# Four projections by seven products of quarter sums in place of eight

### What does this kernel compute?

```
x = x + mix                    # mix ends in y @ w_out: (512 x 1024) @ (1024 x 1024), once per layer
x = x + cross_attn(rmsnorm(x, g_xattn[i]), ...)
x = x + mlp(rmsnorm(x, g_mlp[i]), w_up[i], w_down[i])
def mlp(h, w_up, w_down):
    return jnp.square(jax.nn.relu(h @ w_up)) @ w_down     # (512 x 4096) @ (4096 x 1024), once per layer
```

### What does the change do?

The four projections are computed by quarters: the rows of the weights (and the features of the activations) are split into an upper and a lower half, the output columns into a left and a right half, and a pair of token tiles into its two tiles. Of the eight products of quarters, seven remain, of sums and differences of quarters. A bank of PSUM holds each of the seven sums over all steps, and is added to one, two, three or four of the quarters of x at the end. Two token tiles make a pass, so there are two passes, and the weights are loaded in each.

A step is a group of 2 MB: two row blocks from the upper half of the rows, two from the lower, all 1024 columns (`halves` lays the array out so on the host, 16 KB in a row for each partition). VectorE forms four sums of the step's activations (`sum_rows`) and overwrites three quarters of the weights in the ring slot, and the fourth, by differences (`mix_weights`), after the products that need them as they were. The cross attentions, the up projections and the third layer's output are as before.

```diff
+    def split(w):
+        for _ in range(2):
+            for j in range(w.shape[0]):
+                out.append((w[j].rearrange("p (k n) -> p k n", k=4), 4, D))
...
-            blocks(t["w_out_e"][0])
+            split(t["w_out_e"][0])
...
+class Folded:
+    BANK_OF = {"a11": 0, "a12": 1, "s4": 2, "s2": 3, "s1": 4, "s3": 5, "a22": 6}
+    ADDS = {"a11": ((0, 0), (0, 1), (1, 0), (1, 1)), "a12": ((0, 0),), "s4": ((0, 1),), "s2": ((0, 1), (1, 1), (1, 0)),
+            "s1": ((0, 1), (1, 1)), "s3": ((1, 1), (1, 0)), "a22": ((1, 0),)}
+    EARLY, LATE, LAST = ("a11", "a12", "s4"), ("s1", "s3", "s2", "a22"), ("s2", "s1", "s3", "a22")
...
+    def product(self, j, name, a, b):
+        bank = self.g.psum[:, self.BANK_OF[name], :]
+        for k in range(2):
+            mm = self.g.nc.tensor.matmul(bank, a[:, k, :], b[:, k, :], start=(j % self.per == 0 and k == 0),
+                                         stop=(j % self.per == self.per - 1 and k == 1))
+        return mm
+    def early(self, pe, j):
...
+        pe.wait_ge(g.landed[gi % RING], 16 * (gi // RING + 1))
+        if j == self.per:
+            pe.wait_ge(*self.added.at(self.freed["a11"]))
+        self.product(j, "a11", self.rows(j, 0, 0), self.quarter(j, 0, 0)).then_inc(self.early_done.up(), 1)
...
+        pe.wait_ge(*self.summed.at(4 * j + 4))
...
+        self.product(j, "s4", self.sums[:, j % 2, 3], self.quarter(j, 1, 1)).then_inc(self.early_done.up(), 1)
+    def late(self, pe, j, names):
+        s = self.sums[:, j % 2]
+        for name in names:
+            if j == self.per:
+                pe.wait_ge(*self.added.at(self.freed[name]))
+            if name == "s1":
+                pe.wait_ge(*self.mixed.at(4 * j + 1))
+                self.product(j, name, s[:, 0], self.quarter(j, 0, 0)).then_inc(self.late_done.up(), 1)
...
+    def sum_rows(self, dve, j):
+        v, s = self.g.nc.vector, self.sums[:, j % 2]
+        if j >= 2:
+            dve.wait_ge(self.g.tiles_done, self.base + j - 1)
+        v.tensor_tensor(s[:, 0], self.rows(j, 0, 1), self.rows(j, 1, 1), ALU.add).then_inc(self.summed.up(), 1)
...
+    def mix_weights(self, dve, j):
...
+        dve.wait_ge(*self.early_done.at(3 * j + 1))
+        v.tensor_tensor(b11, b12, b11, ALU.subtract).then_inc(self.mixed.up(), 1)
+        dve.wait_ge(*self.early_done.at(3 * j + 3))
...
+        v.tensor_tensor(b12, b22, b12, ALU.subtract).then_inc(self.mixed.up(), 1)
...
+def fold_and_turn(g, act, gain, per, scale=None):
...
+                for j in range(fold.n):
+                    fold.early(pe, j)
+                    if j:
+                        fold.late(pe, j - 1, fold.LAST if j == per else fold.LATE)
+                    if per > 4 and per + 2 <= j < per + 6:
+                        unit(j - per - 2)
+                for i in range(3):
+                    if per <= 4:
+                        unit(i)
+                    fold.late(pe, fold.n - 1, fold.LAST[i:i + 1])
+                if per <= 4:
+                    unit(3)
+                pe.wait_ge(*moved_a.at(4))
+                turn(2, 0, 7)
+                turn(2, 1, 0)
+                fold.late(pe, fold.n - 1, fold.LAST[3:])
+                turn(3, 0, 1)
+                turn(3, 1, 2)
...
+                for j in range(fold.n):
+                    if j == per:
+                        fold.add(dve, 0, fold.LAST[:3], scale)
+                        fold.sum_rows(dve, j + 1)
+                        fold.add(dve, 0, fold.LAST[3:], scale)
+                    if j == per - 1:
+                        fold.add(dve, 0, fold.EARLY, scale)
+                    fold.mix_weights(dve, j)
+                    if j not in (0, per, fold.n - 1):
+                        fold.sum_rows(dve, j + 1)
...
-        add_and_turn(g, u, col(g, "g_mix", 1), kgroups=4, scaled=True)
+        fold_and_turn(g, u, col(g, "g_mix", 1), FF // P // 4, g.rstd2)
```

`unit(n)` turns half a tile of pass 0 into bank 7 and first waits until ScalarE has moved the half before it. `per` is the number of steps in a pass, 8 for an MLP and 2 for a mixer. In `second_inputs` the same steps run, the first two tiles are turned between steps of pass 1, and the end becomes:

```diff
+            fold.late(pe, fold.n - 1, fold.LAST)
+            pe.wait_ge(*moved_a.at(4))
+            queries(0)
+            turn(2, 0, 7)
+            turn(2, 1, 0)
+            queries(1)
+            turn(3, 0, 1)
+            turn(3, 1, 2)
+            queries(2)
+            queries(3)
```

More of the change, by code:

```diff
@@ L140, in weight_plan @@
                 add(t["w_in_o"][0], c, c + BANK)
-            blocks(t["w_out_o"][0])
+            split(t["w_out_o"][0])
         blocks(t["wq_x"][l])
@@ L144, in weight_plan @@
         blocks(t["w_up"][l])
-        for c in range(0, D, BANK):
-            for k in range(0, FF // P, KD):
-                add(t["w_down"][l], c, c + BANK, k, k + KD)
+        split(t["w_down"][l])
     for c0, c1 in ((1040, 1552), (0, 512), (512, 1024), (1552, 2064), (2064, 2576)):
@@ L1911, with second_inputs @@
 ARENA = 20148
-def second_inputs(g, u, mod, aq, head_sums, square, diag, st):
+def second_inputs(g, u, mod, aq, head_sums, square, diag, st, sums):
     nc = g.nc
[L1917 to L1924, removed]
+    per = FF // P // 4
+    fold = Folded(g, u, per, sums)
+    aq_base, aq_group = g.tiles, g.taken
+    g.tiles += NT
+    g.done_at.append(g.tiles)
+    g.taken += 1
     columns, columns_read, gates, gates_v, gates_a = (g.counter(n) for n in (
         "columns", "columns_read", "gates", "gates_v", "gates_a"))
-    added, squared, scaled, turned, moved_v, moved_a, aq_squared, aq_read = (g.counter(n) for n in (
-        "added", "squared", "scaled", "turned", "moved_v", "moved_a", "aq_squared", "aq_read"))
+    squared, scaled, turned, moved_v, moved_a, aq_squared, aq_read = (g.counter(n) for n in (
+        "squared", "scaled", "turned", "moved_v", "moved_a", "aq_squared", "aq_read"))
     parts = (0, 1, 3, 4)
@@ L1953, in _, with turn @@
                                  stop=True).then_inc(gates.up(), 1)
-            def turn(t):
+            def turn(t, half, bank):
                 pe.wait_ge(*scaled.at(t + 1))
-                if t >= 2:
-                    pe.wait_ge(*moved_v.at(t - 1))
-                    pe.wait_ge(*moved_a.at(t - 1))
-                for k in range(KD):
-                    mm = nc.tensor.matmul(g.psum[:, 2 * (t % 2) + k // 4, (k % 4) * P:(k % 4) * P + P],
-                                          g.x[:, t, k * P:k * P + P], diag[:, t, :], start=True, stop=True)
-                mm.then_inc(turned.up(), 1)
@@ L1965, in _ @@
[L1965 to L1992, removed]
+                for k in range(4):
+                    ka = 4 * half + k
+                    mm = nc.tensor.matmul(g.psum[:, bank, k * P:k * P + P], g.x[:, t, ka * P:ka * P + P], diag[:, t, :],
+                                          start=True, stop=True)
@@ new lines, in turn, with queries @@
+                mm.then_inc(turned.up(), 1)
+            def queries(m):
+                w = g.slot(aq_group, KD, BANK)
+                if m == 0:
+                    pe.wait_ge(g.landed[aq_group % RING], 16 * (aq_group // RING + 1))
+                pe.wait_ge(*fold.added.at(fold.all + fold.freed[fold.LAST[m]]))
+                if m >= 2:
+                    pe.wait_ge(*moved_v.at(m - 1))
+                    pe.wait_ge(*moved_a.at(m + 3))
+                for k in range(KD):
+                    mm = nc.tensor.matmul(g.psum[:, 3 + m, :], g.hT[:, k, m * P:m * P + P], w[:, k, :], start=(k == 0),
@@ L1993, in _ @@
                                           stop=(k == KD - 1))
                 mm.then_inc(g.tiles_done, 1)
-                if m == 0:
-                    turn(NT - 1)
+            for j in range(fold.n):
+                fold.early(pe, j)
+                if j == 1:
+                    pe.wait_ge(*gates_v.at(2))
+                    pe.wait_ge(*gates_a.at(2))
+                if j:
+                    fold.late(pe, j - 1, fold.LAST if j == per else fold.LATE)
+                if per + 2 <= j < per + 6:
+                    n = j - per - 2
+                    if n:
+                        pe.wait_ge(*moved_a.at(n))
+                    else:
+                        pe.wait_ge(*columns_read.at(4))
+                    turn(n // 2, n % 2, 7)
@@ L2034, in _ @@
             dve.wait_ge(*columns_read.at(4))
[L2035 to L2045, removed]
+            for j in range(fold.n):
+                if j == per:
+                    fold.add(dve, 0, fold.LAST[:3], g.rstd2)
+                    fold.sum_rows(dve, j + 1)
+                    fold.add(dve, 0, fold.LAST[3:], g.rstd2)
+                if j == per - 1:
+                    fold.add(dve, 0, fold.EARLY, g.rstd2)
+                fold.mix_weights(dve, j)
+                if j not in (0, per, fold.n - 1):
+                    fold.sum_rows(dve, j + 1)
+                if j == 1:
+                    row_scales(g)
+                if j == per + 1:
+                    norm(0)
+            fold.add(dve, 1, fold.EARLY + fold.LAST, g.rstd2)
+            norm(2)
+            move(2, 7)
+            move(3, 1)
             for m in range(NT):
@@ L2058, in squares @@
             def squares(t):
```

(19 more changed lines are left out.)

174 lines of the change are left out of this document (153 added, 21 removed).

### What does the profiler show before the change?

One profiled execution on the slowest core, in us unless ns is written; L12 is line 12 of the kernel. 1 busy time (PEld: TensorE's weight loads), 2 busy tenths in 40 slices (PEclk: granted clock), 3 DMA queues, 4 the chain that ended last, 5 costly groups with the idle time before them and its releaser, 6 DMA issues. The chain is left out here.

```text
span 3017.4 us, 24596 instructions
## 1 busy us (share of the span) xinstructions
PE 2816.8 (93%) x9741; PEld 1274.1 (42%) x9741; DVE 762.7 (25%) x1934; ACT 437.7 (15%) x966; POOL 56.5 (2%) x149
## 2 busy tenths in 40 slices
PE   8999998999999999999999899797999888889898
PEld 4546554444444444444544444454333323323232
DVE  2398532010001313340000244644111111111111
ACT  2124422000001012211000122341000000000000
POOL 0000000000000000110000010000000000000000
PEclk9999999999999999999999999898999999999999
DMA  7130021221221211672122111223999999999998
GB/s 282 70 109 18 1 69 57 84 84 56 84 84 60 84 48 47 223 269 84 56 84 74 43 52 56 77 85 152 429 428 428 428 429 428 428 428 429 429 428 366
DMA packets 107471, 570.70 MB, mean 189 GB/s; under 512 B 11578, under 2 KB 12364, under 8 KB 82940
## 3 DMA queue, kind: packets, MB, share of 16 engines
q1 hardware_dynamic: 99248, 538.64, 44.3%
q0 software_dynamic: 6768, 29.43, 2.8%
q10 hardware_dynamic: 1372, 1.51, 0.2%
HBM read 567.43 MB, written 6.32 MB: 190 GB/s over the span
## 5 line engine op out<-in xcount | busy, mean ns | idle before, releaser
L205 PE MATMUL banks<-hT,ring 128*128 128x512 f32 x1024 | 441.3, 594 | 5.1 <-PEq L298 5.1
L205 PEld LDWEIGHTS banks<-hT,ring 128*128 128x128 f32 x1024 | 195.0, 191 | 250.3 <-issue 250.3
L2897 PE MATMUL banks<-ring,second_arena 128*64 128x512 f32 x1024 | 232.0, 597 | 29.7 <-DMA ring<-in_w_up 16.0
L1979 PE MATMUL banks<-ring,second_arena 128*128 128x512 f32 x512 | 222.5, 597 | 0.0
L324 PE MATMUL banks<-ring,m_u 128*128 128x512 f32 x512 | 220.3, 592 | 1.6 <-PEq L178 1.6
L2897 PE MATMUL banks<-second_arena 128*64 128x512 f32 x768 | 174.5, 598 | 17.4 <-DMA second_arena<-in_w_gate 15.1
L1979 PEld LDWEIGHTS banks<-ring,second_arena 128*128 128x128 f32 x512 | 98.2, 192 | 122.9 <-issue 122.9
L324 PEld LDWEIGHTS banks<-ring,m_u 128*128 128x128 f32 x512 | 97.0, 190 | 123.4 <-issue 123.4
L2897 PEld LDWEIGHTS banks<-ring,second_arena 128*64 128x64 f32 x1024 | 70.0, 136 | 184.1 <-issue 133.6
L2897 PE MATMUL banks<-ring,mod 128*64 128x512 f32 x512 | 114.7, 597 | 13.5 <-DMA ring<-in_w_down 13.5
L3017 DVE TENSOR_TENSOR x_rows<-banks,x_rows 128x512 f32<-128x512 f32 x64 | 44.3, 692 | 282.5 <-PE banks L2933 282.5
(11 more groups left out here) (560 smaller groups left out, 2875.3 us busy)
## 6 DMA issues: line engine op xcount, KB each, us to landing
ring<-in_w_up SPq DMA_DIRECT2D x48, 2048.0 KB, 30.4
ring<-in_w_down SPq DMA_DIRECT2D x48, 2048.0 KB, 33.5
ring<-in_w_gate SPq DMA_DIRECT2D x32, 2048.0 KB, 34.0
second_arena<-in_w_gate SPq DMA_DIRECT2D x32, 2048.0 KB, 30.7
second_arena<-in_w_down SPq DMA_DIRECT2D x24, 2048.0 KB, 35.4
second_arena<-in_w_up SPq DMA_DIRECT2D x16, 2048.0 KB, 32.4
hT<-in_w_up SPq DMA_DIRECT2D x16, 2048.0 KB, 33.8
second_arena<-in_w_ada POOLq DMA_DIRECT2D x32, 768.0 KB, 4.7
```

The lines of the kernel that those rows point to most:

```text
L205: mm = nc.tensor.matmul(o, w[:, k, a:z], src[:, ka, 0:ntok], start=(ka == 0), stop=(ka == kc * kgroups - 1))
L1979: mm = nc.tensor.matmul(g.psum[:, b * NT + m, :], u[:, ka, m * P:m * P + P], w[:, k, :], start=(ka == 0), stop=(ka == KD * kgroups - 1))
L2897: mm = nc.tensor.matmul(g.psum[64 * e:64 * e + 64, bank, :], lhs(q * half + k)[:, 64 * e:64 * e + 64], w[:, e, k, :], start=first, stop=last)
```

### How long did it take before?

| what | us |
|---|---|
| median of 3 runs | 3019.49 |
| lowest and highest | 3012.93, 3019.72 |
| the profiled execution | 3019.15 |
| its span, first to last instruction | 3017.4 |
| TensorE busy with matmuls | 2816.8 |
| VectorE busy | 762.7 |
| ScalarE busy | 437.7 |
| moved by transfers | 570.70 MB |
| mean granted TensorE clock, as a share of full speed | 0.983 |

### Faster or slower?

Faster: a run takes 2.8% less time than it did.

The changed kernel takes 2933.79 us (median of 4 runs, 2931.66 to 2934.69) against 3019.38 (4 runs, 3012.93 to 3019.72): a ratio of 0.972, 95% interval 0.9704 to 0.9737. The profiled execution took 2934.38 us. The forecast was 2938, the range 2924 to 2972. One execution in this document, of the last experiment, fell into a slower state (3005.33 us at a granted clock of 0.934) and is left out of that experiment's figures.

What follows compares the result with a forecast made beforehand. Array instructions bound the four changed stages; time saved there moves the transfer-bound expert stretch forward. Terms: -68.8 - 15.8 + 0.3 + 2.8 = -81.5 us from 3019.15, giving 2937.6, stated as 2938; range 2924 to 2972.

Steps and rivals of the forecast that it cites:

- Instructions removed: Both down projections and both mixers: 2 x 64 and 2 x 16 fewer matmul instructions at 0.430 us, 68.8 us saved.
- Waits between products: Nearly each of 280 products has one or two waits; taken as costing nothing, at most 0.352 us each, 99 us.
- VectorE in time: Folded steps: VectorE's sums and mixes, 6.6 us against 12.0 on the array, are ready when needed; cost taken as zero.
- Transfers covered: Weights come twice, 42 MB more; a group lands 7.8 us after issue, with 24.1 us from free slot to need.
- The second MLP's end: Second MLP's stage: 10.0 us of waits on VectorE's scale and the slow-clock work after them go, 15.8 us saved.
- The mixers' wait: In each of two mixers the array waits for ScalarE to move a half tile before tile 2: 1.4 us added.
- The ends elsewhere: Stage tails other than the second MLP's: about neutral, +0.1 us booked for each of three stages.
- What was left at zero: All stages with the same instructions in both kernels: a difference of 0 us was forecast.
- Later stages lose fewer slow-clock starts: Possible reason for a time below 2925 us: fewer starts at the lower clock in later stages; chance 0.06.
- VectorE as the clock of the steps: Rival: VectorE sets the steps' time; a microsecond late in each of 40 steps gives 2978 us; chance 0.15.
- idle time ahead of the s4 products: Sign that the forecast is wrong: the array idles before the s4 products because VectorE's sums are late; no size given.
- the lower clock shows only behind gaps of 2 us and more: In the prediction's trace rows, the array's lower clock (1.2 of 2.4 GHz) follows only gaps of at least 2 us.

Runs made afterwards that it cites:

- the last experiment: Against the changed kernel, tile 2's first half is turned into the bank of s4 and tile 3's last half into bank 7; 2930.54 us, ratio 0.9721.

### Why was the prediction right?

- **Instructions removed, 68.8 us.** Shown: 27.5 us in each MLP between eight products and seven in the same order, in the second with the small products at its start taken out; in the mixers 6.4 us, which is 16 instructions (6.9) less half a microsecond, and there the two kernels' ends differ too.
- **Waits between products, nothing, with 0.352 us as the upper end.** Shown at nothing. When a product does start on an empty array, its price can now be read: with VectorE late a step is longer by 1.69 us and the idle shown is 1.43, so 0.26 go on top, inside the bounds.
- **VectorE in time.** Sums 1.4 us and at the change of pass 1.3 us ahead of their need were forecast; in the first MLP the last sum of a step ends at 777.77 and its product starts at 779.45, and at the change of pass at 825.83 and 827.52, so 1.7 us both times. Two details of the prediction are wrong and cost nothing: the additions to x are 14 a pass, not 13 (six of the early products, then the seven and the one that it names), and the sums' 256 elements don't lie between its two rows of 512 and 2048 but below both. The line held there too, 0.42 us for 0.43, and the mixes took the 1.22 us that it gave:

```profile
777.35 0.42 DVE L469 TENSOR_TENSOR x_sums<-m_u,x_sums 128x256 f32<-128x256 f32 x1
...
825.41 0.42 DVE L469 TENSOR_TENSOR x_sums<-m_u,x_sums 128x256 f32<-128x256 f32 x1
...
779.45 7.03 PE L423 MATMUL banks<-ring,x_sums 128*128 128x512 f32 x16
...
827.52 7.03 PE L423 MATMUL banks<-ring,x_sums 128*128 128x512 f32 x16
...
L482 DVE TENSOR_TENSOR ring<-ring 128x1024 f32<-128x1024 f32 x40 | 49.0, 1225 | 1.4
...
L465 DVE TENSOR_TENSOR x_sums<-m_u 128x256 f32<-128x256 f32 x16 | 6.7, 418 | 0.0
```

- **Transfers covered.** 24.1 us of cover were forecast and 8.1 to land measured; 12 us of cover changed nothing.
- **The second MLP's end, 15.8 us.** Shown by the eight products in the new order, to a tenth, with the small products at the stage's start taken out.
- **The mixers' wait, 1.4 us each.** It was 1.23, and 1.17 came back with another bank.
- **The ends elsewhere, +0.1 each.** The first MLP gained 0.2 more than forecast, and its end shows where. TensorE's rows there, first of the kernel before, then of the changed kernel:

```profile
947.19 2.10 PE L312 MATMUL banks<-ident,x_rows 128*128 128x128 f32 x16
951.84 8.80 PE L1744 MATMUL banks<-hT,ring 128*128 128x512 f32 x16 [2.55 <-PEq L298]
```

```profile
915.11 1.04 PE L528 MATMUL banks<-ident,x_rows 128*128 128x128 f32 x8
915.98 1.88 PE L423 MATMUL banks<-ring,m_u 128*128 128x512 f32 x4
918.71 1.09 PE L528 MATMUL banks<-ident,x_rows 128*128 128x128 f32 x8 [0.84 <-DVE x_rows L502]
```

  Before, 4.65 us lie behind the last product (947.19 to 951.84). Now 3.64 lie behind it (four instructions from 915.98 on, then until 921.34), and 0.87 more are the eight turns ahead of it: 4.51, so 0.1 less where 0.1 more was booked.
- **What was left at zero.** 2.75 us of the 84.8 came from stages that no edit touches. Their sum runs from 2371.0 to 2378.4 us over the nine profiles here, so it is not the change's. "Later stages lose fewer slow-clock starts" had been given as a reason for a time under 2925; it goes either way. How near 2938 came to the measured time is therefore partly luck, as these stages alone can move it by 7 us; what bears the mechanism is the four stages, forecast at -81.5 and measured at -82.05.
- The rival with the highest chance, VectorE as the clock of the steps, did not come about, but its sign, idle time ahead of the s4 products, was well chosen: three extra sums were enough for it at the change of pass.

### What carries over to other kernels?

A stage in which the matrix engine never pauses can be priced by counting its instructions, and an algorithm with fewer products is worth its count if every sum that it adds has its own slack: work out for each added operation from when to when it can run, and compare the smallest gap, not the busy share of the helping engine; where that engine goes through several steps without a pause, add up all that was added in them. A new loop order can be worth as much as the arithmetic beside it (15.8 of 43 us here, because a chain on another engine got a cover); take the two apart by running the order with the old arithmetic.

### What did the runs show of the hardware?

In this kernel a stage of the same instructions can take one length or another from profile to profile. The odd mixer took 115.55 to 115.71 us in six of the nine kernels' profiles and 117.25 in the other three with the identical program, as the following rows show for its first sixteen matmuls, after the same pause: the changed kernel's, in the timeline rows of the section on the result, took 7.11 us, and those of the kernel with three repeated sums 8.80:

```profile
920.33 8.80 PE L1976 MATMUL banks<-hT,ring 128*128 128x512 f32 x16 [1.54 <-PEq L519]
```

In both, some 0.85 us of idle and eight turns of 1.09 us stand ahead of the pause of 1.54. Behind that the array goes on sometimes at the full clock (granted 1.00 over the sixteen matmuls) and sometimes at first at the lower one (0.81). The prediction had read from its rows that the lower clock shows only behind gaps of 2 us and more; this row shows it behind a shorter one. All stages without an edit together spread by some 7 us between profiles, more than the small edits tried here; 1.7 of that is shown to be this, the rest was not taken apart. Only the lengths of the single stages, which mostly repeat to a few hundredths, tell such edits apart. What decides between the two lengths from run to run stays open.
